# A four-layer fp32 transformer kernel: inputs and weights laid out on the host by the kernel's own units

## The diff under test

All weights that units take by columns (q and k, v, gate and up, projection) are laid out in numpy so that a unit is one contiguous piece with 4 KB for each partition; before, such a unit came in runs of 1 or 2 KB, gate-and-up and q-and-k units in two transfers. x and the side input also come turned, and the gains come as one turned table. So the turns of x at the start of layer one, of the side input in each layer and of both parts of the gains are gone from TensorE. ScalarE makes the high half of x unit by unit ahead of the first four weight units, from `x_t`, and VectorE the low half. x by rows, for h, is loaded behind the fourth unit, and ScalarE's two squares for the first norm stand before the split of the fifth unit rather than two units later. The warm-up has 9 spins in place of 4 + 7. In layer one each of the first two units runs whole, in place of a pair that goes by token tile.

```diff
-X_AT = {0: (0,), 2: (1, 2, 3)}
+ROWS_BEHIND = 3
...
 # turn_events
-            if s == 0 and L == 0:
-                ev.append(("gain", 0))
             for n, first in enumerate((0, U_GU0, U_GATE - 1)):
-                if s in (first, first + 1):
+                if s in (first, first + 1) and (L, n) != (0, 0):
                     ev += [("x", L, n, q) for q in halves_at(s - first)]
-            if s == GAIN_SLOT and L == 0:
-                ev.append(("gain", 1))
...
-            if s == SIDE_SLOT:
-                ev.append(("side", L))
...
 # SyncE
-                parts = []
-                for sx, (w, off) in enumerate(((gate, 0), (up, at))):
-                    src = w[2 * b * P:(2 * b + 2) * P, bass.ds(c0 + off, GC_COLS)]
-                    parts.append((dst[:, sx], src.rearrange("(k p) c -> p k c", p=P), 1))
-                return parts
+            def gu_part(L, u, g, b):
+                return [(raw[:, u % RING, :], a["gu"][L][bass.ds(g, 1), b].rearrange("g p c -> p (g c)"), 2)]
...
+                    if u < QK_UNITS:
+                        sp.dma_start(x_t[:, 2 * u:2 * u + 2, :], a["x_t"][:, 2 * u:2 * u + 2, :])\
+                            .then_inc(x_t_in[u], 16)
...
+                        load(u, [(raw[:, u % RING, :], a["qk"][L, j, b], 2)])
...
+                        load(u, [(raw[:, u % RING, :], a["v"][L, j, b - QK_UNITS], 2)])
+                    if u == ROWS_BEHIND:
+                        for t in range(T):
+                            sp.dma_start(h[:, t, :], a["x"][0, t * P:(t + 1) * P, :]).then_inc(x_in[t], 16)
...
 # ScalarE
+            def split_x(b):
+
+                act.wait_ge(x_t_in[b], 16)
+                act.activation(xhi[:, 2 * b:2 * b + 2, :], x_t[:, 2 * b:2 * b + 2, :], ACT.Copy).then_inc(x_t_hi, 1)
+
+            split_x(0)
+            act.wait_ge(gains_in, 16)
             split_first(0)
+            split_x(1)
             split_first(1)
-            turn_x(0, 0, [1])
+            for b in (2, 3):
+                split_x(b)
+                split(b, unit_parts(0, b))
+            for t in range(T):
+                act.wait_ge(x_in[t], 16)
+            norm(0, 0)
...
 # VectorE
                     if L == L_DA and s == GAIN_SLOT:
-                        e = EV[("gain", 1)]
-                        dve.wait_ge(turned, e + 1)
-                        dve.tensor_copy(gain[:, 16:GAIN_ROWS], tb[e % 2][:, 16:GAIN_ROWS]).then_inc(turn_out[e % 2], 1)
-                        wait_out(dve, e)
...
+                        dve.wait_ge(side_hi, L + 1)
+                        dve.tensor_tensor(plo[:, :, :], side[:, :, :], phi[:, :, :].bitcast(F32), ALU.subtract)\
+                            .then_inc(side_lo, 1)
...
 # TensorE
             pe.wait_ge(consts, 2)
-            spin(4)
-            pe.wait_ge(first_gains_in, 16)
-            turn(EV[("gain", 0)], [gain_rows[0:16, :]])
+            spin(9)
...
-                    if (L, s) == (0, 0):
-                        turn_x(L, 0, [0], h_start)
-                        spin(7)
-                    if L == L_DA and s == GAIN_SLOT:
-                        use(EV[("gain", 1)])
-                        pe.wait_ge(gains_in, 16 * 12)
-                        turn(EV[("gain", 1)], [gain_rows[0:GAIN_ROWS, :]])
...
-                    if s == SIDE_SLOT:
-                        e = EV[("side", L)]
-                        use(e)
-                        pe.wait_ge(side_in, 16 * (L + 1))
-                        turn(e, [side[:, t, k * P:(k + 1) * P] for k in range(2) for t in range(T)])
-                    if s == 0:
-                        first_pair(L, 0, s, lambda: turn_x(L, 0, halves_at(1), h_start), h_start)
+                    if s == 0 and L:
+                        first_pair(L, 0, s, lambda: turn_x(L, 0, halves_at(1), h_start))
...
 # host
+    def transposed(m):
+        return m.T.reshape(-1, P, m.shape[0]).transpose(1, 0, 2)
...
+    def gu_units(gate, up):
+        w = _np.stack([gate, up]).reshape(2, 4, 2, P, NG, GC_COLS)
+        return w.transpose(4, 1, 3, 2, 0, 5).reshape(NG, 4, P, 1024)
```

More of the change, by code:

```diff
@@ L209 @@
 EV = {x: n for n, x in enumerate(EV_LIST)}
-SPLIT = count([x for x in EV_LIST if x[0] in ("x", "o", "g", "side") or x[0] == "qk" and split_scores(x[1])])
+SPLIT = count([x for x in EV_LIST if x[0] in ("x", "o", "g") or x[0] == "qk" and split_scores(x[1])])
 NORMS = [(L, n) for L in range(2) for n in range(3)] + [(1, 3)] + [(L, n) for L in range(2, 4) for n in range(3)]
@@ L275, in build @@
         plo = sb("plo", [P, 2, S], F32R)
-        side = sb("side", [P, T, PD])
+        side = sb("side", [P, PD // P, S])
         qkv = sb("qkv", [P, 2, T, 768])
@@ L281, in build @@
         bias = sb("bias", [P, T, HG, 1024])
+        x_t = aT[:, :, :].rearrange("p t c -> p (t c)").rearrange("p (k s) -> p k s", s=S)
         o = sb("o", [P, T, 256])
@@ L286, in build @@
         ident = sb("ident", [P, P])
-        gain_rows = sb("gain_rows", [P, P])
         gain = sb("gain", [P, GAIN_ROWS])
@@ L340, in build @@
         turn_out = [sem(f"turn_out{b}") for b in range(2)]
-        x_in, nab_in = [sem(f"x_in{q}") for q in range(4)], [sem(f"nab_in{i}") for i in range(2)]
+        x_in, nab_in = [sem(f"x_in{t}") for t in range(T)], [sem(f"nab_in{i}") for i in range(2)]
+        x_t_in, x_t_hi, x_t_lo = [sem(f"x_t_in{b}") for b in range(QK_UNITS)], sem("x_t_hi"), sem("x_t_lo")
         gains_in, side_in, misc_in = sem("gains_in"), sem("side_in"), sem("misc_in")
-        first_gains_in, lam_loaded = sem("first_gains_in"), sem("lam_loaded")
+        side_hi, side_lo, lam_loaded = sem("side_hi"), sem("side_lo"), sem("lam_loaded")
         gains_ready = sem("gains_ready")
@@ L381, in rs @@
             return rstd[:, i, t:t + 1]
-        qkv_cols = [[(w, x * D) for x in range(3)] for w in (a["da_w_qkv"][0], a["na_w_qkv"][0], a["sb_w_qkv_2"][0])]
-        qkv_cols.append([(a["fox_w_q_2"][0], 0), (a["shared_w_kvf_2"], 0), (a["shared_w_kvf_2"], D)])
         wo_w = [a["da_w_o"][0], a["na_w_o"][0], a["sb_w_o_2"][0], a["fox_w_o_2"][0]]
[L388 to L392, removed]
         down_w = [a["ffn_w_down"][0], a["ffn_w_down"][1], a["ffn_w_d_2"][0], a["ffn_w_d_2"][1]]
-        proj_w = [a["ple_w_proj"][0], a["ple_w_proj"][1], a["ple_w_proj_2"][0], a["ple_w_proj_2"][1]]
         pgate_w = [a["ple_w_gate"][0], a["ple_w_gate"][1], a["ple_w_gate_2"][0], a["ple_w_gate_2"][1]]
-        side_x = [a["p"][0, 0], a["p"][1, 0], a["p_2"][0, 0], a["p_2"][1, 0]]
         block = ctx.enter_context(nc.Block())
@@ L471, in _ @@
                     if u < 2:
-                        dst = raw[:, u, :].rearrange("p (k s c) -> p k s c", k=2, s=2)
                         for k in range(2):
-                            kb = 2 * b + k
-                            src = a["da_w_qkv"][0, kb * P:(kb + 1) * P, 0:2 * D].rearrange("p (s c) -> p s c", s=2)
-                            sp.dma_start(dst[:, k], src[:, :, 0:256]).then_inc(part_in[kb], 16)
+                            sp.dma_start(raw[:, u, 512 * k:512 * k + 512], a["qk"][0, 0, b, :, 512 * k:512 * k + 512])\
+                                .then_inc(part_in[2 * b + k], 16)
                     elif b < QK_UNITS:
-                        dst = raw[:, u % RING, :].rearrange("p (k s c) -> p s k c", k=2, s=2)
-                        load(u, [(dst[:, x], w[2 * b * P:(2 * b + 2) * P, at + j * 256:at + j * 256 + 256]
-                                  .rearrange("(k p) c -> p k c", p=P), 1) for x, (w, at) in enumerate((q_w, k_w))])
-                    else:
[L482 to L485, removed]
+                        load(u, [(raw[:, u % RING, :], a["qk"][L, j, b], 2)])
+                    else:
+                        load(u, [(raw[:, u % RING, :], a["v"][L, j, b - QK_UNITS], 2)])
+                    if u == ROWS_BEHIND:
+                        for t in range(T):
+                            sp.dma_start(h[:, t, :], a["x"][0, t * P:(t + 1) * P, :]).then_inc(x_in[t], 16)
                 for kb in range(KB):
@@ L490, in _ @@
                     u = base + U_GU0 + b
-                    load(u, gu_parts(L, u, b, 0))
+                    load(u, gu_part(L, u, 0, b))
                 with sp.Fori(0, NG - 1) as i:
@@ L494, in _ @@
                         u = base + U_FFN + b
-                        load(u, gu_parts(L, u, b, i * GC_COLS + GC_COLS), i)
+                        load(u, gu_part(L, u, i + 1, b), i)
                     for b in range(2):
@@ L499, in _ @@
                         load(u, [(raw[:, u % RING, :], src.rearrange("g p c -> p (g c)"), 2)], i)
-                def proj_parts(u, half):
-                    dst = raw[:, u % RING, :].rearrange("p (k c) -> p k c", k=2)
-                    return [(dst, proj_w[L][:, half * 512:half * 512 + 512].rearrange("(k p) c -> p k c", p=P), 2)]
                 for b in range(2):
@@ L509, in _ @@
                     u = base + U_PROJ + b
-                    load(u, proj_parts(u, b))
```

(133 more changed lines are left out.)

31 lines of the change are left out of this document (removed).

## The program it belongs to

```python
hn = rmsnorm(h, norm_mix[i])
h = h + attention(hn @ w_qkv) @ w_o
h = h + (silu(n @ w_gate) * (n @ w_up)) @ w_down        # n = rmsnorm(h, norm_ffn[i]), 2816 wide
gate = sigmoid(rmsnorm(h, norm_ple[i]) @ ple_w_gate[i])
h = h + gate * (p[i] @ ple_w_proj[i])                   # p: side input, 256 wide
```

## Baseline

| | before |
|---|---|
| time, median of 3 runs | 1353.93 us (1352.37 to 1354.23) |
| profiled execution, time | 1353.7 us |
| its span | 1351.7 us |
| PE busy | 1336.1 us, 99% |
| DVE busy | 912.0 us, 67% |
| ACT busy | 784.2 us, 58% |
| POOL busy | 110.2 us, 8% |
| mean granted PE clock | 0.999 |
| DMA | 239.22 MB in 169653 packets, mean 177 GB/s; 136555 under 2 KB |

### One profiled run, no edit

The page is one execution under the profiler, slowest core; times in us unless marked ns, Lnnn a source line. Parts: engine busy times, 40 slices in busy tenths (PEclk is TensorE's granted clock), DMA queues, the critical chain, the costliest instruction groups (busy, mean ns, idle before and its releaser), DMA issues.

```text
span 1351.7 us, 20110 instructions
## 1 busy us (share of the span) xinstructions
PE 1336.1 (99%) x6534; PEld 1092.3 (81%) x6534; DVE 912.0 (67%) x1585; ACT 784.2 (58%) x1416; POOL 110.2 (8%) x174
## 2 busy tenths in 40 slices
PE   9999999999999999999999999999999999999998
PEld 7787888888887788888887788888887778888887
DVE  6777766556787756665788776666677877666665
ACT  7665655546665655554676565555567756555544
POOL 4031222200000000000010000000002210000000
PEclk9999999999999999999999999999999999999999
DMA  9444677766554465555644456565555445655561
GB/s 297 139 138 131 195 223 217 217 205 183 191 164 141 141 202 187 186 186 187 199 140 152 140 156 197 186 188 187 191 169 180 157 140 156 202 186 186 186 199 51
DMA packets 169653, 239.22 MB, mean 177 GB/s; under 512 B 13531, under 2 KB 136555, under 8 KB 169594
## 3 DMA queue, kind: packets, MB, share of 16 engines
q1 hardware_dynamic: 166586, 229.41, 53.3%
q0 software_dynamic: 2800, 8.48, 3.2%
q10 hardware_dynamic: 208, 0.55, 0.1%
HBM read 237.27 MB, written 1.13 MB: 176 GB/s over the span
## 4 chain that ended last, share of the span: by engine, by line
PE 95%; DVE 3%; ACT 1%; issue 0%; DMA 0%; POOL 0%; SPq 0%; DVEq 0%
PE acc L1354 17%; PE acc L1356 17%; PE acc L1355 17%; PE sc L1356 11%; PE sc L1354 11%; PE sc L1355 11%; PE turn L1481 6%; PE turn L1561 1%; PE sc L1521 1%; PE sc L1516 1%; DVE wlo L968 1%; PE turn L1545 1%; DMA h<-in_x 0%; ACT z L800 0%; DVE z L1054 0%
## 5 line engine op out<-in xcount | busy, mean ns | idle before, releaser
L968 DVE SCALAR_TENSOR_TENSOR wlo<-raw,gain,whi 128x512 fp32r<-128x512 f32 (+2 forms) x612 | 429.4, 757 | 23.0 <-ACT whi L715 23.0
L715 ACT ACTIVATE whi<-raw,gain 128x512 fp32r<-128x512 f32 (+2 forms) x612 | 404.0, 722 | 29.7 <-PE acc L1356 22.1
L1354 PE MATMUL sc<-whi,xhi 128*128 128x512 f32 x640 | 253.0, 395 | 0.0
L1356 PE MATMUL sc<-whi,xlo 128*128 128x512 f32 x640 | 249.7, 390 | 0.0
L1355 PE MATMUL sc<-wlo,xhi 128*128 128x512 f32 x640 | 249.3, 389 | 0.0
L1354 PE MATMUL acc<-whi,xhi 128*128 128x512 f32 x576 | 233.9, 406 | 1.1 <-DVE wlo L968 0.6
L1356 PE MATMUL acc<-whi,xlo 128*128 128x512 f32 x576 | 225.4, 391 | 0.0
L1355 PE MATMUL acc<-wlo,xhi 128*128 128x512 f32 x576 | 225.3, 391 | 0.0
L966 DVE TENSOR_TENSOR wlo<-raw,whi 128x1024 fp32r<-128x1024 f32 x120 | 141.9, 1217 | 0.0
L1356 PEld LDWEIGHTS sc<-whi,xlo 128*128 128x128 f32 x640 | 120.2, 188 | 25.6
L1355 PEld LDWEIGHTS sc<-wlo,xhi 128*128 128x128 f32 x640 | 120.3, 188 | 24.0
(11 more groups left out here) (179 smaller groups left out, 1553.3 us busy)
## 6 DMA issues: line engine op xcount, KB each, us to landing
raw<-in_ffn_w_gu SPq DMA_DIRECT2D x176, 256.0 KB
raw<-in_ffn_w_gate SPq DMA_DIRECT2D x88, 256.0 KB
raw<-in_ffn_w_up SPq DMA_DIRECT2D x88, 256.0 KB
raw<-in_ffn_w_down SPq DMA_DIRECT2D x44, 512.0 KB
raw<-in_ffn_w_d SPq DMA_DIRECT2D x44, 512.0 KB
raw<-in_ple_w_gate SPq DMA_DIRECT2D x32, 512.0 KB
raw<-in_da_w_qkv SPq DMA_DIRECT2D x32, 256.0 KB, 3.9
raw<-in_na_w_qkv SPq DMA_DIRECT2D x32, 256.0 KB
```

What stands on the lines that cost most here:

```text
L715: ins = act.activation(whi[:, u % RING, c0:c1], raw[:, u % RING, c0:c1], ACT.Copy, scale=scale)
L968: ins = dve.scalar_tensor_tensor(out=lo, in0=w, scalar=gain[:, g:g + 1], in1=hi.bitcast(F32), op0=ALU.mult, op1=ALU.subtract)
L1354: pe.matmul(dst, xh, wh, start=first, stop=False)
L1356: return pe.matmul(dst, xl, wh, start=False, stop=last)
```

## Forecast, written ahead of the run

TensorE was taken to bound the kernel, busy 1336.1 of 1351.7 us. Start 3.0, second turn of the gains 3.7 and side input 1.5 sum to 8.2 us, from 1353.9 to 1345.7 us, range 1341.5 to 1350.5.

## On the chip

Change in run time: -0.2%.

The kernel after takes 1350.66 us (median of 14 runs, 1350.03 to 1352.48), the one before 1353.73 us in runs beside it (14 runs, 1351.89 to 1355.47). The ratio is 0.998, with a 95% interval of 0.9973 to 0.9987: faster, by about 3.1 us, where 8.2 us were forecast. The profiled execution took 1350.9 us, its span is 1348.9 us.

The account below looks back on a forecast made before the run.

Parts of the forecast that it names:

- the largest term: First layer, second turn of the gains goes: 2.2 us of TensorE's wait and 1.5 us of lowered clock, together 3.7 us less.
- the term for the start: Kernel start, turns of x and gains go and first matmul comes sooner: 3.0 us less, after 1.0 given back.
- that for the side input: Side input's four turns go, at most 0.52 us each; the first layer's gives nothing, three count: 1.5 us less.
- The 4 KB runs: Weight loads: wider DRAM runs for weights that already arrive in time bring nearly nothing by themselves.
- the turns of x that go (with their waits): Start: second quarter's turn and wait (0.63 + 0.64), eight turns (1.04), wait for a weight's low part (0.64): 2.9 us less.
- the earlier first matmul: Start: x lands near 4.0 us, first real matmul begins near 6.3 instead of 7.42: 1.1 us less.
- 1.0 us given back for two squares on ScalarE: Start: the norm's two squares now stand ahead of the fifth unit's split on ScalarE, costing 1.0 us.
- The strongest way to the other side: Start: first units' 1.5 MB and x rows land later, gaps of some 3 us drop the clock, z late: 1355 us.

## Afterwards

### Why the prediction had the main gain right and the start wrong

The forecast was faster, 1345.7 us; measured were 1350.66 against 1353.73, just above the upper bound of 1350.5. The direction and the largest term were right; the term for the start had the wrong sign, and that for the side input was more than four times too large.

**The main cause of the gain: one small turn of the gains.** In the middle of the first layer of the kernel before, TensorE turned the 115 rows of the gains and soon after stood 3.14 us, because VectorE copied the turned gains out of PSUM only behind the low parts of two weight pieces and of an attention output (1.41 and 0.68 us); the clock fell to 0.50, the lower level of 1.2 GHz, for the next 3.01 us. The forecast was 3.7 us for taking this away. The two traces show 3.45 there, and a kernel that loads those gains by columns and is otherwise the one before took 1350.13 us against 1353.18, ratio 0.9977 (0.9968 to 0.9986): the whole of what the change won. A wait of 1.09 us for z, the operand of the next turn, stayed, where 0.9 was forecast, and behind it the clock stayed at 1.00.

The times of many runs point to the clock's part as well. Of the 23 runs of the kernel before beside that experiment, the five with a mean granted clock of 1.0 took 1352.33 us (median) and the four with 0.997 took 1354.78. By estimate, 3.01 us at half clock are 0.0011 of the mean, so a run whose mean is given as 1.0 had no such stretch. The kernel with the gains by columns took 1350.05 us in its four runs at 1.0, 2.3 us less than the first group, which is about what the shorter wait (3.14 to 1.09 us) and the turn make without the clock. So by this estimate the clock did not fall in every run of the kernel before, and the median gain of about 3 us is a mixture. The kernel after shows no such tie: its runs with 0.998 took 1350.32 to 1350.81 us, and the median of those at 1.0 is 1350.57.

**The 4 KB runs: nothing, as forecast.** TensorE is busy 99% of the span and waits for no weights behind the start. With the weights alone in the new layout the kernel took 1353.21 us against 1352.92, ratio 0.9997 (0.9988 to 1.0006), while packets fell from 169653 to 68820.

**The start: forecast 3.0 us less, measured 1.39 us more.** This is the step that failed: the second copy of x costs time where the transfers already fill the DMA engines, and the sum had nothing for it. It summed the turns of x that go (with their waits), the earlier first matmul and 1.0 us given back for two squares on ScalarE. The DMA share of the kernel before is 1.01 from 8 to 24 us, at 334 GB/s: the DMA engines were in use all the time, though TensorE waited only 0.64 us twice there. The change puts one more MB in, since x comes turned and by rows; at that rate this is 3.1 us, an estimate. The first turned piece of x reached ScalarE at 4.52 and not near 4.0, the first matmul came at 6.93 and not at 6.3, waits of 1.36, 1.15 and 1.46 us opened behind it, at 14, 21 and 25 us, and the first scores of the attention came at 29.43 where they had come at 28.04. The last of these waits came from the eighth unit of weights, which landed 12.55 us after its issue and held ScalarE until 23.55.

Four kernels show what the start cost. With the whole start put back (x loaded once and turned by TensorE, and the norm, the warm-up and the first units as before) and the rest as changed, they came at 27.61 and the kernel took 1349.18 us. Without the rows, and with the norm as late as before, they came at 26.62 and the kernel took 1348.21 us; the same kernel with the rows had them at 29.06 and took 1351.71 us. With a further MB at the place of the rows, in the kernel after, they came at 30.85 and it took 1353.23 us. So an MB there cost 1.4 to 2.4 us in the traces and 2.6 to 3.5 in the medians. These runs add or take loads ahead of the eighth unit; they do not part the bytes from the time that SyncE needs to issue them, and no run loads the rows at a later place. The norm's place on ScalarE, for which 1.0 us was given back, was not the cause: with it put back behind the sixth unit the kernel took 1351.71 us, the waits at 14 and 21 us were gone, and the one at 25 us had grown from 1.46 to 2.17.

A part of the miss is in the reading of the turns. The sum took their busy time, 0.63 and 1.04 us, but matmuls overlap: from their starts to the next matmul's are 0.39 and 0.79 us (9.73 to 10.12, 11.59 to 12.38). That is 0.5 us of the 3.0.

**The side input: forecast 1.5 us less, measured 0.32.** Three turns of the side input, at most 0.52 us each, were counted in full. They took 0.44 each, but VectorE sets the pace at the end of the output projection: it still makes the side input's low half there, and the next turn of h waits 0.35 us for its addition to h. Landmarks behind the three turns moved ahead by 0.09, 0.12 and 0.11 us. That the first layer's turn would give nothing, as it stood inside a wait, was right in kind: the wait there for the low half of the attention's output grew from 0.98 to 1.4 us.

**The rest.** 3.45 - 1.39 + 0.32 = 2.38, and the spans differ by 2.8. Of what is left, 0.32 us lie between the middle of the first layer and the second layer: 289.07 us before and 288.75 after. The kernel with the weights' layout alone has 288.75 there too, and the one with nothing but the gains by columns, which has the old runs, 288.83. So it comes neither from x nor from the side input nor, for the most part, from the layout; the one profiled execution before may just have been slow there. 0.14 us in the attention of the fourth layer were not traced. The strongest way to the other side had been named as x rows and first units that land later, at 1355 us; it had the late landings, but sized them as the whole kernel's loss and left them out of the sum, and its drops of the clock did not come: the granted clock stayed at 1.00 over the first 24 us.

With 4 KB runs the core moved 419 GB/s from 12 to 16 us, where the kernel before moved 369. By the Trainium skill (DMA: Bandwidth & Descriptors, Bandwidth) one core alone reached 425 GB/s from HBM to SBUF in a transfer of 16 MB issued by GpSimd, and each of two cores that stream from the same memory gets about 358. This kernel runs on one core, and its 419 GB/s agrees with the first figure. Not all of the step from 369 to 419 is the weights' layout: with that alone the core moved 396 GB/s in the same stretch, and 366 against 334 from 8 to 24 us. The transfers of the start did run faster, and the extra MB still outweighed it.

### What to carry to other kernels

When an input is laid out a second way to spare turns, count its bytes in the stretch where it is loaded: if the DMA share is near 1 there, expect the bytes to cost time, up to their full time, however little work the busiest engine keeps. Here one MB was 3.1 us by the rate, and adding or taking it moved the medians by 2.6 to 3.5. A tiny operation in a fixed order of shared buffers can hold the busiest engine for as long as its consumer is late. Where the clock falls behind such a wait it adds to it: here 1.5 us to one of 3.14. Work taken off the busiest engine is worth something only where the next thing that it meets is ready; look at who sets the next wait.

### What the runs showed of the hardware that was not expected

The clock did not follow the length of a wait alone. In the kernel with the rows twice TensorE waited 1.82 us behind its warm-up and ran its first unit partly at the lower level, as its windows show (the third column from the end is PEclk):

```profile
7.35:9.00 1.65, 1.65 (x6) 1.08 (x7) 1.56 (x3) 1.60 (x4) 1.04 (x2) 0.87 1.05 400
9.00:11.00 2.00, 2.00 (x6) 1.63 (x5) 1.91 (x3) 1.35 (x3) 0.00 (x0) 0.50 1.05 416
```

In the same run the wait of 2.61 us ahead of 22.97 left the clock at 1.00 from 20 to 24 us, and in the kernel after the wait of 1.53 us behind the warm-up cost no clock. What tells these apart no run here isolates.

With the DMA share at 1.02 to 1.03 when it was issued, a single 512 KB unit took 12.55 us from issue to landing, although the core moved only 175 to 201 GB/s from 18 to 21 us of that time. So the rate in a window does not tell when a given transfer lands.
